# A fused transformer block: its opening taken feature tile by feature tile

### Which function is being tuned?

```python
mod = (silu(c) @ w_ada + b_ada).reshape(b, 3, 3, 1024)   # w_ada: 1024 x 9216
shift, scale = mod[:, 0, 0], mod[:, 0, 1]
y = x * rsqrt(mean(x * x, axis=-1) + 1e-6) * norm_w[0]
h = y * (1 + scale[:, None, :]) + shift[:, None, :]
g, u = split(h @ w13, 2)                                  # 1024 x 5632
x = x + 0.5 * gate[:, None, :] * ((silu(g) * u) @ w2)
```

### What was edited?

x comes transposed from the host, as four transfers of two feature tiles, straight into xT; TensorE's transposes and the copies to xT go. ScalarE squares each tile from xT into one of four buffers, and TensorE sums all eight itself, with eight fp32 matmuls of ones. The w_ada columns are sorted by feature tile: transfer k holds all that tile k needs (shift and scale, all 1024 rows of c). Transfers 0 and 1 come ahead of weight slots 0 to 2, the other six behind. Rows, copy, turn, gain and norm are done for each tile by itself. TensorE does rows and turn of tiles 0 and 1, then slot 0 by tiles 0 and 1, slot 1 by tiles 0 and 1, slot 2 by tiles 0 and 1 with the rows and turn of tile 2 and the rows of tile 3 between; then for each tile 2 to 7 all three slots, with the next tile's turn behind slot 0's high products, and the rows of the tile after that at the end. A few semaphores are merged or renamed; waits and orders further on are the same.

```diff
...
+        def first_high_pe(pe, u, k):
+            w = slice(k * P, (k + 1) * P)
+            slot_ready(pe, S_FFN1 + u)
+            pe.wait_ge(nh_done, k + 1)
+            pe.matmul(ps[:, u, :], wh[:, u, w], hH[:, k, :], start=k == 0, stop=False)
+            pe.matmul(ps[:, u, :], wl[:, u, w], hH[:, k, :], start=False, stop=False)
+        def first_low_pe(pe, u, k):
+            w = slice(k * P, (k + 1) * P)
+            pe.wait_ge(nl_done, k + 1)
+            last = pe.matmul(ps[:, u, :], wh[:, u, w], hL[:, k, :], start=False, stop=k == KD - 1)
+            if k == KD - 1:
+                last.then_inc(slot_done, 1)
         ROWS_AT = (5, 7)
...
+        def rows_pe(pe, k):
+            pe.wait_ge(s_praw[k], 16)
+            if k >= 2:
+                pe.wait_ge(s_copied, k - 1)
+            for c in range(KD):
+                q = c % 4
+                last = pe.matmul(ps[32 * q:32 * q + 32, ROWS_AT[k % 2], 0:2 * P], cwide[:, c, :], praw[:, k, c, :],
+                                 start=c < 4, stop=c >= 4, skip_group_check=True, tile_position=(0, 32 * q))
+            last.then_inc(s_rows, 1)
+        def turn_rows_pe(pe, k):
+            pe.wait_ge(s_copied, k + 1)
+            for v in range(2):
+                last = pe.matmul(ps[:, 6, 4 * k + 2 * v:4 * k + 2 * v + 2], prow[:, k % 2, v * P:(v + 1) * P], pick_row[:, :],
                                  start=True, stop=True, skip_group_check=True)
             last.then_inc(ada_t, 1)
         def first_pe(pe):
             pe.wait_ge(ffn_mul, 1)
-            halves_pe(pe, (0, 1), range(4))
-            for g in range(4):
-                rows_pe(pe, 1, g)
+            rows_pe(pe, 1)
+            warm_pe(pe, 4)
             turn_rows_pe(pe, 1)
-            halves_pe(pe, (2,), range(4))
-            halves_pe(pe, (0, 1), range(4, KD))
-            halves_pe(pe, (2,), range(4, KD))
+            warm_pe(pe, 8)
+            for u in range(2):
+                for k in range(2):
+                    first_high_pe(pe, u, k)
+                    first_low_pe(pe, u, k)
+            rows_pe(pe, 2)
+            first_high_pe(pe, 2, 0)
+            first_low_pe(pe, 2, 0)
+            turn_rows_pe(pe, 2)
+            first_high_pe(pe, 2, 1)
+            first_low_pe(pe, 2, 1)
+            rows_pe(pe, 3)
+            for k in range(2, KD):
+                first_high_pe(pe, 0, k)
+                if k + 1 < KD:
+                    turn_rows_pe(pe, k + 1)
+                for u in range(1, 3):
+                    first_high_pe(pe, u, k)
+                for u in range(3):
+                    first_low_pe(pe, u, k)
+                if k + 2 < KD:
+                    rows_pe(pe, k + 2)
             pe.wait_ge(ffn_mul, 2)
...
-            sp.dma_start(xin[:, :, 0:T], xd[:, 0:T].rearrange("(a p) d -> p a d", p=P)).then_inc(s_x, 16)
-            sp.dma_start(xin[:, :, T:], xd[:, T:].rearrange("(a p) d -> p a d", p=P)).then_inc(s_x2, 16)
-            for d in range(8):
-                sp.dma_start(praw[:, 2 * d:2 * d + 2, :], ada[2 * d:2 * d + 2].rearrange("u p n -> p u n")).then_inc(s_praw[d], 16)
-                for u in range(RING) if d == 3 else ():
+            for c in range(4):
+                sp.dma_start(xT[:, 2 * c:2 * c + 2, :], xd[:, 2 * c:2 * c + 2, :]).then_inc(s_x[c], 16)
+            for k in range(KD):
+                sp.dma_start(praw[:, k, :, :].rearrange("p (u c) n -> p u (c n)", u=2), ada[2 * k:2 * k + 2].rearrange("u p n -> p u n")).then_inc(s_praw[k], 16)
+                for u in range(RING) if k == 1 else ():
                     sp.dma_start(raw[:, u, :], ws[u]).then_inc(loaded[u], 16)
-            sp.wait_ge(s_x2, 16)
-            sp.dma_start(cst[:, 2:, :], constd[:, 2:, :]).then_inc(s_x2, 16)
+            sp.dma_start(cst[:, 2:, :], constd[:, 2:, :]).then_inc(s_cst, 16)
...
-            return nt[:, k % 2, :] if k < KD - 1 else sq[:, :]
+            return (nt[:, 0, :], nt[:, 1, :], sq[:, :], acc[:, :])[k % 4]
         def warm_pe(pe, n):
             for _ in range(n):
-                pe.matmul(ps[:, 2, 0:P], const("ident"), const("ones"), start=True, stop=True)
-        def rows_act(act, half):
-            act.wait_ge(s_rows, half + 1)
-            act.activation(prow[:, half, :], ps[:, ROWS_AT[half], :], ACT.Copy).then_inc(s_copied, 1)
+                pe.matmul(ps[:, 3, 0:P], const("ident"), const("ones"), start=True, stop=True)
+        def rows_act(act, k):
+            act.wait_ge(s_rows, k + 1)
+            if k >= 2:
+                act.wait_ge(ada_t, k - 1)
+            act.activation(prow[:, k % 2, :], ps[:, ROWS_AT[k % 2], 0:2 * P], ACT.Copy).then_inc(s_copied, 1)
...
             for k in range(KD):
...
+                act.wait_ge(s_x[k // 2], 16)
+                if k >= 4:
+                    act.wait_ge(acc_step, k - 3)
+                act.activation(first_square(k), xT[:, k, :], ACT.Square).then_inc(sq_done, 1)
+            act.wait_ge(ms_done, 1)
+            act.activation(rs[:, :], ps[:, 4, :], ACT.Ln, bias=epsc[:, :], scale=1.0 / D).then_inc(rs_step, 1)
             rows_act(act, 0)
-            split_hi(act, 0)
-            split_hi(act, 1)
-            norm_high_act(act, 0, mod[:, 0:8], range(4), between=lambda e: split_hi(e, 2))
-            rows_act(act, 1)
-            norm_high_act(act, 0, mod[:, 0:8], range(4, KD))
+            act.wait_ge(rs_step, 1)
+            act.activation(rs[:, :], rs[:, :], ACT.Exp, scale=-0.5).then_inc(rs_step, 1)
+            for k in range(KD):
+                norm_high_act(act, 0, mod[:, 0:8], (k,))
+                for u in range(RING) if k == 1 else ():
+                    split_hi(act, u)
+                if k + 1 < KD:
+                    rows_act(act, k + 1)
...
-            pe.wait_ge(s_x, 16)
             for k in range(KD):
...
+                pe.wait_ge(sq_done, k + 1)
+                last = pe.matmul(ps[:, 4, :], const("ones"), first_square(k), start=k == 0, stop=k == KD - 1)
+                last.then_inc(acc_step if k < KD - 1 else ms_done, 1)
+            pe.sem_inc(acc_step, 1)
+            pe.wait_ge(s_cact, 6)
+            rows_pe(pe, 0)
+            warm_pe(pe, 4)
             turn_rows_pe(pe, 0)
-            warm_pe(pe, 15)
+            warm_pe(pe, 12)
             ffn_pe(pe, 0, S_FFN1, 0)
...
+        def first_gain_dve(dve, k):
+            dve.wait_ge(ada_t, k + 1)
+            dve.tensor_tensor(mod[:, k:k + 1], ps[:, 6, 4 * k:4 * k + 1], mod[:, k:k + 1], ALU.add).then_inc(ada_r, 1 if k < KD - 1 else 2)
+            dve.scalar_tensor_tensor(gain[:, k:k + 1], ps[:, 6, 4 * k + 2:4 * k + 3], bias_one[:, k:k + 1],
+                                     col("norm_w", k), ALU.add, ALU.mult).then_inc(ada_r if k < KD - 1 else gain_done, 1)
+        def first_scaled_dve(dve, k):
+            if k < KD - 1:
+                dve.wait_ge(ada_r, 2 * k + 2)
+            else:
+                dve.wait_ge(gain_done, 1)
+            if k >= 2:
+                dve.wait_ge(nl_done, k - 1)
+            dve.scalar_tensor_tensor(nt[:, k % 2, :], xT[:, k, :], gain[:, k:k + 1], rs[:, :], ALU.mult, ALU.mult).then_inc(nt_done, 1)
+        def first_low_dve(dve, k):
+            dve.wait_ge(ada_r, 2 * k + (1 if k < KD - 1 else 2))
+            dve.wait_ge(nh_done, k + 1)
+            dve.scalar_tensor_tensor(hL[:, k, :], nt[:, k % 2, :], mod[:, k:k + 1], hH[:, k, :].bitcast(F32),
+                                     ALU.add, ALU.subtract).then_inc(nl_done, 1)
...
+            dve.tensor_tensor(pick_row[:, :], pick_two[:, 0, :], pick_two[:, 1, :], ALU.add).then_inc(s_cact, 1)
             for k in range(KD):
...
+                first_gain_dve(dve, k)
+                if k == 0:
+                    dve.wait_ge(rs_step, 2)
+                first_scaled_dve(dve, k)
+                first_low_dve(dve, k)
+                for u in range(RING) if k == 1 else ():
+                    split_lo(dve, u)
             ffn_dve(dve, 0, S_FFN1, 0)
```

More of the change, by code:

```diff
@@ L72 @@
     ADA_TILES.append(ADA_TILES[-1] + KD * len(_vs))
-ADA_R = [6]
+ADA_R = [2 * KD]
 for _vs in ADA_GROUPS:
@@ L125, in build @@
         with ExitStack() as ph:
[L126 to L128 removed]
+            praw = sb("praw", [P, KD, KD, 2 * P], F32, ph)
+            prow = sb("prow", [P, 2, 2 * P], F32, ph)
             cwide = sb("cwide", [P, KD, 32], F32, ph)
+            pick_two = sb("pick_two", [P, 2, 2], F32, ph)
             pick_row = sb("pick_row", [P, 2], F32, ph)
+            bias_one = sb("bias_one", [P, KD], F32, ph)
         W = T + TC
@@ L270, in build @@
         s_small = sem("s_small")
-        s_x = sem("s_x")
+        s_x = [sem(f"s_x{i}") for i in range(4)]
+        s_cst = sem("s_cst")
         s_praw = [sem(f"s_praw{i}") for i in range(8)]
@@ L487, in ffn_pair_pe @@
                 gemm(pe, ps[:, 2 * p + u, :], s0 + 2 * p + u, g, 6, hH, hL).then_inc(slot_done, 1)
[L489 to L502, removed]
@@ L504, in build @@
-        ROWS_AT = (5, 7)
[L506 to L522, removed]
+        def first_high_pe(pe, u, k):
```

(40 more changed lines are left out.)

84 lines of the change are left out of this document (30 added, 54 removed).

### What does the profiler show before the change?

How to read it: one execution, slowest core, us unless ns; L and a number is a source line. 1 busy time by engine, 2 the same in 40 slices (tenths; PEclk the granted TensorE clock), 3 DMA queues, 4 the chain that set the end, 5 groups by cost and what they waited for, 6 DMA issues and landing times. The chain is left out here.

```text
span 2268.9 us, 38485 instructions
## 1 busy us (share of the span) xinstructions
PE 2231.3 (98%) x14870; PEld 1849.6 (82%) x14870; DVE 1473.1 (65%) x1956; ACT 940.6 (41%) x1546; POOL 448.5 (20%) x539
## 2 busy tenths in 40 slices
PE   7999999999999999999999999999999999899998
PEld 5888888687788888888888888888888887688887
DVE  5766543766445766644557777767677678757767
ACT  4232322654433422233434555444544555552234
POOL 0111000020000111100034444333334344111102
PEclk9999999999999999999999999999999999999999
DMA  8776643221233666633221212212112111222222
GB/s 313 246 232 219 197 148 102 79 84 58 68 102 98 222 218 228 216 116 103 93 74 49 64 49 67 66 57 66 57 57 63 60 61 63 62 84 94 92 93 75
DMA packets 70340, 255.07 MB, mean 112 GB/s; under 512 B 7600, under 2 KB 7856, under 8 KB 70192
## 3 DMA queue, kind: packets, MB, share of 16 engines
q1 hardware_dynamic: 52048, 186.87, 26.0%
q0 software_dynamic: 18144, 66.08, 8.7%
HBM read 250.83 MB, written 2.10 MB: 111 GB/s over the span
## 5 line engine op out<-in xcount | busy, mean ns | idle before, releaser
L327 DVE TENSOR_TENSOR wl<-raw,wh 128x1024 fp32r<-128x1024 f32 x331 | 418.2, 1264 | 403.4 <-ACT wh L322 400.2
L331 PE MATMUL ps<-hH,wh 128*128 128x512 f32 x1640 | 652.4, 398 | 4.2 <-issue 2.1
L333 PE MATMUL ps<-hH,wl 128*128 128x512 f32 x1640 | 639.6, 390 | 0.0
L332 PE MATMUL ps<-hL,wh 128*128 128x512 f32 x1640 | 638.5, 389 | 0.0
L322 ACT ACTIVATE wh<-raw 128x1024 fp32r<-128x1024 f32 x331 | 348.2, 1052 | 224.6 <-PE ps L333 220.7
L331 PEld LDWEIGHTS ps<-hH,wh 128*128 128x128 f32 x1640 | 308.0, 188 | 70.6 <-issue 7.8
L333 PEld LDWEIGHTS ps<-hH,wl 128*128 128x128 f32 x1640 | 307.8, 188 | 66.1
L332 PEld LDWEIGHTS ps<-hL,wh 128*128 128x128 f32 x1640 | 308.2, 188 | 61.5 <-issue 1.4
L741 POOL DMA_DIRECT2D araw<-in_ada x120 | 63.7, 531 | 720.4 <-DVE aacc L755 386.7
L2088 POOL TENSOR_TENSOR XR<-XR,fp 128x512 f32<-128x512 f32 x112 | 148.5, 1326 | 288.1 <-ACT KQ L1766 233.9
L755 DVE SCALAR_TENSOR_TENSOR aacc<-araw,cols,aacc 128x1024 f32<-128x1024 f32 x115 | 147.5, 1282 | 9.2 <-DVE aacc L755 1.2
(11 more groups left out here) (416 smaller groups left out, 3665.4 us busy)
## 6 DMA issues: line engine op xcount, KB each, us to landing
raw<-in_ws SPq DMA_DIRECT2D x331, 512.0 KB, 3.5
araw<-in_ada POOLq DMA_DIRECT2D x120, 512.0 KB, 4.8
praw<-in_ada SPq DMA_DIRECT2D x8, 1024.0 KB, 16.4
xin<-in_x SPq DMA_DIRECT2D x2, 1024.0 KB, 6.8
out_x<-xout SPq DMA_DIRECT2D x3, 512.0 KB, 2.6
cin<-in_ctx POOLq DMA_DIRECT2D x1, 1024.0 KB, 5.2
mask<-in_mask POOLq DMA_DIRECT2D x1, 512.0 KB, 3.6
traw<-in_dfts POOLq DMA_DIRECT2D x1, 512.0 KB, 3.8
```

The costliest lines, as they stand in the source:

```text
L327: dve.tensor_tensor(wl[:, j, :], raw[:, j, :], wh[:, j, :].bitcast(F32), ALU.subtract).then_inc(lo_ready, 1)
L331: pe.matmul(o, a_hi, b_hi, start=start, stop=False, **kw)
L332: pe.matmul(o, a_hi, b_lo, start=False, stop=False, **kw)
L333: return pe.matmul(o, a_lo, b_hi, start=False, stop=stop, **kw)
```

### What were the times without the change?

| | |
|---|---|
| median of three runs | 2272.19 us |
| the profiled execution: its span | 2268.9 us |
| what lies around the span (median less span) | 3.3 us |
| TensorE busy | 2231.3 us, 98% |
| VectorE, ScalarE, GpSimd busy | 65%, 41%, 20% |
| moved by DMA | 255 MB, mean 112 GB/s |
| first product of slots and activations begins | 28.06 us |
| slot 3's first product begins | 51.19 us |

### Did it help?

The edit hardly moved the run time (+0.34%).

The changed kernel takes 2280.85 us (median of five runs, 2277.0 to 2282.12), the kernel before 2272.06 in the same session (2271.46 to 2272.2): ratio 1.0034, interval [1.0023, 1.0045]. It is slower by 8.8 us. The five runs of the changed kernel spread over 5 us, those of the kernel before over less than 1; in the larger groups measured later beside the experiments (10 to 29 runs) those of the kernel before spread over 2 to 3.4.

The account below looks back on a forecast made before the run. TensorE, busy 98% of the span, was taken as the bound. Start -1.0, handover +2.7 and +4.9 between gave +6.6 us on 2272.19, so 2278.8; forecast's own range +4 to +9, overall range 2273.8 to 2283.

Parts of the forecast that it names:

- The clock rival: TensorE's clock falls in the two 2.7 us idle stretches, 1.45 each: +9.5 us, 2281.7; chance 10%.
- The row group's price: TensorE's new row group of 8 matmuls of 256 columns: 0.87 us in a row, 1.0 alone.
- The rival of cheap row groups: Row groups cost 0.33 us or less, bound by weight load; not slower, +2.5 us, 2274.7; chance 13%.
- the case of a faster kernel: Rows, clock and handover all at their low ends: -1.7 us, 2270.5; chance 7%.
- The start: Opening up to the first product: products start at 27.05 us, 1.0 earlier than before.
- The handover: Slot 0's last product to slot 3: 3.37 us, no longer covered by slot 2's products; +2.7 us of idling.
- The rival without a wait in front of slot 3: Slot 3's high part comes early, so no idling before it: +3.9 us, 2276.1; chance 9%.
- the loop from hH to hH: Tiles 2 to 7: the other bound on tile pace, 3.3 us against TensorE's 3.8; it binds at tile 7.
- 1.19 before slot 4: Slot 4's wait for a low part behind three modulation sums on VectorE stays 1.19 us.
- The third load for the modulation sums: POOL's third load is in by 59.8, when VectorE wants it: costs nothing, or up to 0.5 us.
- A rule weighed: Whether idling costs TensorE its clock: the longest idle stretch, 2.27 us, was read as costing none.
- The start's clock loss: Mean square's first 2.9 us of matmuls at half rate lose 1.45 us; bounds nothing and 3.0.

Follow-up runs that it names:

- a1: The changed kernel run again with no edit, as yardstick for the runs beside it: 2281.25 us, ratio 1.0039.
- b4: Changed kernel with several edits: early row groups back to back, fewer warm-ups before turn 1, 8 before the squares, slot 2's tiles 4 to 7 held, earlier loads: 2271.8 us.
- a4: Changed kernel with slot 2's products of tiles 4 to 7 held back behind the others to fill the handover: 2280.43 us, ratio 1.0037.
- c2: a4 with 17 instead of 8 warm-ups before the first product and GpSimd's loads started at tile 4: 2277.23 us, ratio 1.0022.
- a2: Changed kernel with ten more warm-ups behind the last product of slots 0 to 2, before slot 3: 2280.49 us, ratio 1.0039.
- a3: Changed kernel with 17 instead of 8 warm-ups before the first product and ten more before slot 3: 2279.25 us, ratio 1.0033.
- b1: Changed kernel with 8 warm-up matmuls in front of the mean square's: 2277.54 us, ratio 1.0027.
- b2: Kernel before the change with 8 warm-up matmuls in front of its transposes: 2272.54 us, ratio 1.0003.
- c1: b4 with each tile's turn and next row group in one block ahead of its products, two held slot 2 tiles before tile 7: 2270.45 us, ratio 0.9992.
- c3: Kernel before the change without the 15 warm-ups behind its first turn: 2273.38 us, ratio 1.0007.

### Why was the prediction right, and where it was not?

The forecast, 2278.8, is 2.05 below the median. The sign is right, and the opening of the profiled execution came step by step as worked out. That its difference fits to 0.2 is partly luck: it is the fastest of the ten runs of this kernel and kept its clock in front of the first product, and it is set against a profile before that was itself fast. The clock rival's 2281.7 lies nearer to the median than the forecast does.

| step | forecast | after |
|---|---|---|
| TensorE free of the squares | 15.1 | 15.57 |
| turn 1 | 22.1 | 22.79 |
| first product | 27.05 | 27.42 |
| tile 2 | 34.45 | 34.70 |
| tiles 3 to 6, apart | 3.8 | 3.85 |
| tile 7 | 52.95 | 53.20 |
| slot 0's last product | 54.4 | 54.67 |
| slot 3 | 57.8 | 58.04 |

- The row group's price between bounds of 0.13 and 1.7, taken as 1.0 alone: 1.0 (15.57 to 16.57). The rival of cheap row groups, and with it the case of a faster kernel, falls.
- The start, "1.0 earlier than now": 0.6 earlier in the profile after, 0.8 later in a1's. The queue of warm-ups and row groups in front of turn 1 was counted rightly; with most of it gone, turn 1 comes some 3.7 us sooner (b4).
- The handover, 3.37 us with its cover gone: 3.37. The rival without a wait in front of slot 3 falls. Given back, the cover returns 1.8 to 1.9 of the 2.7 (a4, c2); the loop from hH to hH takes 0.7 of the rest (1.04 of idle in front of tile 7 instead of 0.35).
- "1.19 before slot 4": it is 0 in the profile after, because the half rate in slot 3 used it up. The forecast for the end holds all the same.
- The third load for the modulation sums, "nothing, or up to 0.5": nothing in the first profile and a2, 0.53 in a1, 0.86 in a3, 1.09 in a4. The bound is right for the changed kernel.

The step that failed is the one under "A rule weighed": that 2.27 us of idling costs no clock, drawn from one row. The same pause in b1's profile, on TensorE's timeline, goes the other way:

```profile
1959.89 0.50 PE L332 MATMUL ps<-y0H,wh 128*128 128x512 f32 x1 [2.25 <-DVE y0L L1949]
...
1961.46 0.63 PE L332 MATMUL ps<-y0H,wh 128*128 128x512 f32 x1
1961.88 0.63 PE L333 MATMUL ps<-y0L,wh 128*128 128x512 f32 x1
```

In the first profile after, the one at 1959.66 stayed at full rate behind 2.27. Of all 13 profiles of this case, before, after and the eleven experiments, six fell to half rate behind this pause of 2.25 to 2.27 us (b1, b2, b4, c1, c2, c3); in front of the first product three of five fell behind 2.23 or 2.24 us (a1, a2, a4, but not the first and b1), and in front of slot 3 two of three behind 2.51 or 2.53 us (the first and a1, but not b1). So a pause of this length sometimes costs the clock and sometimes not, and one execution can't tell. The Trainium skill, "TensorE: Matmul & The Clock Gate", section "What's actually happening", says that the throttled state is the default and that activity releases it. The rows of 58.04, a1 and c3 agree: behind idle time the clock is at the lower level. The rival built on it was half right: of its two stretches the one in front of slot 3 costs 0.1 when the clock falls (slot 4's wait takes the rest), and the one in front of the first product costs 0 (first profile) or 1.5 (a1).

The start's clock loss was mis-sized in the same way: 1.45 forecast with a bound of 3.0; 1.6 in the first profile, 3.2 in a1. Both terms are paid because the opening is now one serial queue. In the kernel before, the first is hidden behind the wait for the third chunk (b2), and the second doesn't arise while the 15 warm-ups fill the pause; without them it is paid there too (c3). Together they are a1's 2.95 of lateness at slot 3.

The other miss is arithmetic. I put 3.3 us around the span of the kernel before; in every later execution of that kernel 1.6 to 1.7 lie around it, so the profiled one, whose own time isn't on record, would be at 2270.6, 1.5 faster than the median. 8.8 = 6.4 + 3.85 (the profiled run after below its median) - 1.46 (the one before below its own). The two clock terms are large enough for the 2.4 between the two differences, but only a1's profile shows them together, and why the profile before was the faster one by 1.5 stays open.

Open: the share of x's landing in the spread. The sum of squares starts at 6.98 in a1 and at 8.36 in a4, with the same transfers in front. Open too: the 0.9 that a1 loses between slot 4 and 1960 us, and the part of b1's 3.7 that its profile doesn't explain.

### What carries over to other kernels?

Where work is cut finer so that it can start earlier, write down the engine's queue instruction by instruction, fillers too: here twenty warm-ups among the row groups and turns held back the start that the finer chunks had bought. Then ask for every piece that now ends late what it used to cover; slots that ended one after the other hid each other's handover, and three that end together pay for it. And look at several executions before a price is read from one: here the profiled one lay 4 us below the median of its kernel.

### What did the runs show of the hardware?

- Behind idle stretches of 2.23 to 2.53 us TensorE falls to half rate (1.2 GHz: 0.43 a product instead of 0.23) in some executions and not in others: 11 of the 21 such stretches counted above. It shows at once (58.04, 58.60) or some products later (28.87, then 30.14). The products are at full rate again from 61.16 in the first profile, by 34.36 in a1, and in c3, behind 3.28 us, from 33.98.
- The granted clock reads 1.00 over 6.90 to 16.00 in a1, though the first passes stand 0.85 to 0.98 apart and the last 0.43; over 27 to 35 it reads 0.79 for the same kind of loss. At the start of this program the spacing tells more than the column.
- A wave of four 128x256 float32 passes in column strips of 32 costs half of what one of 512 columns costs: four such waves take 1.0 (15.57 to 16.57), as two of 512 columns do (21.95 to 22.94 in the earlier trace rows).
